# Expert weights in five buffers of 4 MB instead of ten of 2 MB, with the activation transposed ahead of the one-hot matrix

**Trace summary.** The page is one execution under the profiler, slowest core; times in us unless marked ns, Lnnn a source line. Parts: engine busy times, 40 slices in busy tenths (PEclk is TensorE's granted clock), DMA queues, the critical chain, the costliest instruction groups (busy, mean ns, idle before and its releaser), DMA issues.

```text
span 1241.9 us, 15506 instructions
## 1 busy us (share of the span) xinstructions
PE 1198.4 (96%) x6726; PEld 630.8 (51%) x6726; DVE 349.9 (28%) x657; ACT 298.7 (24%) x495; POOL 151.3 (12%) x57
## 2 busy tenths in 40 slices
PE   8999999999999999999999999999999999999996
PEld 8999899998333333333333333333334333333332
DVE  4757942375111211111211121111112111211113
ACT  5856444433111111111111111111111111111112
POOL 4553365752000000000000000000000000000000
PEclk9999999999899999999999999999999999999999
DMA  9955345657999999999999999999999999999994
GB/s 301 317 172 158 120 137 192 201 194 312 424 389 427 429 427 425 429 429 427 427 427 427 429 427 426 428 427 427 427 429 427 427 426 429 429 427 426 427 429 166
DMA packets 76630, 454.16 MB, mean 366 GB/s; under 512 B 5488, under 2 KB 50672, under 8 KB 51984
## 3 DMA queue, kind: packets, MB, share of 16 engines
q1 hardware_dynamic: 76560, 453.13, 89.7%
HBM read 452.07 MB, written 1.05 MB: 365 GB/s over the span
## 4 chain that ended last, share of the span: by engine, by line
PE 89%; DMA 4%; DVE 4%; ACT 2%; issue 1%; SPq 0%; DVEq 0%; ACTq 0%
PE ps L731 34%; PE ps L559 18%; PE ps L784 18%; PE ps L678 4%; DMA buffer<-in_w_gate_up 4%; PE ps L696 3%; PE ps L725 2%; PE ps L698 2%; PE ps L690 2%; ACT area_b L964 1%; PE ps L777 1%; PE ps L772 1%; DMA ring<-in_w_in 1%; DVE w_lo L1002 1%; PE ps L770 1%
## 5 line engine op out<-in xcount | busy, mean ns | idle before, releaser
L731 PE MATMUL ps<-buffer,area_b 128*64 128x512 f32 x2048 | 459.6, 595 | 2.2 <-DMA buffer<-in_w_gate_up 2.2
L731 PEld LDWEIGHTS ps<-buffer,area_b 128*64 128x64 f32 x2048 | 141.0, 137 | 288.4 <-issue 278.5
L784 PE MATMUL ps<-buffer,area_b 128*64 128x512 f32 x1024 | 229.4, 601 | 21.6 <-ACT area_b L964 21.6
L482 POOL TENSOR_TENSOR w_lo<-ring,w_hi 128x1024 fp32r<-128x1024 f32 x44 | 137.8, 3131 | 138.9 <-ACT w_hi L838 129.8
L784 PEld LDWEIGHTS ps<-buffer,area_b 128*64 128x64 f32 x1024 | 71.0, 138 | 158.2 <-issue 130.3
L559 PE MATMUL ps<-a_hi,w_hi 128*128 128x256 f32 x512 | 147.2, 287 | 3.1 <-DVE a_lo L1110 3.1
L559 PE MATMUL ps<-a_lo,w_hi 128*128 128x256 f32 x512 | 145.5, 284 | 0.0
L559 PE MATMUL ps<-a_hi,w_lo 128*128 128x256 f32 x512 | 145.4, 284 | 0.0
L1240 DVE TENSOR_SCALAR area_a<-ps 128x512 f32<-128x512 f32 x32 | 22.1, 692 | 433.5 <-PE ps L731 433.5
L1256 DVE SCALAR_TENSOR_TENSOR y_lo<-ps,w_slot,y_hi 128x512 fp32r<-128x512 f32 x64 | 48.0, 751 | 290.6 <-ACT y_hi L967 259.4
L838 ACT CAST w_hi<-ring 128x2048 fp32r<-128x2048 f32 x43 | 82.0, 1906 | 108.8 <-PE ps L559 108.7
(11 more groups left out here) (165 smaller groups left out, 1000.0 us busy)
## 6 DMA issues: line engine op xcount, KB each, us to landing
buffer<-in_w_gate_up SPq DMA_DIRECT2D x128, 2048.0 KB, 25.6
buffer<-in_w_down SPq DMA_DIRECT2D x64, 2048.0 KB, 26.3
ring<-in_w_in SPq DMA_DIRECT2D x32, 1024.0 KB, 6.6
ring<-in_w_conv_out SPq DMA_DIRECT2D x4, 1024.0 KB, 5.2
ring<-in_w_attn_out SPq DMA_DIRECT2D x4, 1024.0 KB, 5.1
ring<-in_w_out SPq DMA_DIRECT2D x4, 1024.0 KB, 5.2
h_tok<-in_x SPq DMA_DIRECT2D x2, 512.0 KB, 4.3
out_hidden<-area_a SPq DMA_DIRECT2D x4, 256.0 KB, 3.0
```

The lines of the kernel that those rows point to most:

```text
L482: pool.tensor_tensor(w_lo[:, n % AHEAD, UNIT // 2:], ring[:, n % RING, UNIT // 2:], w_hi[:, n % AHEAD, UNIT // 2:].bitcast(F32), ALU.subtr ...
L731: mm = pe.matmul(ps[h * SLOTS:(h + 1) * SLOTS, GATE + b, :], xg_t[:, 2 * (u % 2) + r2, (u // 2) * SLOTS:(u // 2 + 1) * SLOTS], buffer_of(i ...
L784: return pe.matmul(ps[h * SLOTS:(h + 1) * SLOTS, Y0 + n, :], act_t[:, r2, v * SLOTS:(v + 1) * SLOTS], buffer_of(it, GU_UNITS + v)[:, lo:lo ...
```

**Old kernel.**

- time, median of 3 (range): 1242.32 us (1242.03 to 1243.56)
- profiled execution, its time and its span: 1243.88 us, 1241.9 us
- TensorE matmul, busy: 1198.4 us (96%)
- VectorE, ScalarE, GpSimd busy: 349.9, 298.7, 151.3 us
- DMA moved: 454.16 MB, mean 366 GB/s
- chain that ended last, by engine: PE 89%, DMA 4%, DVE 4%, ACT 2%
- load of 2 MB, from issue to landing, median: 25.6 us (w_gate_up), 26.3 us (w_down)

**Computes.**

```python
logits = hn @ router_w + router_b            # 32 experts, the top 4 of each token are used
for e in range(32):                          # xb: the tokens that chose expert e
    gu = xb @ w_gate_up[e] + b_gate_up[e]    # w_gate_up[e]: 1024 x 2048
    gate = jnp.minimum(gu[:, :1024], 7.0)
    up = jnp.clip(gu[:, 1024:], -7.0, 7.0)
    act = (up + 1.0) * (gate * jax.nn.sigmoid(1.702 * gate))
    y = act @ w_down[e] + b_down[e]          # w_down[e]: 1024 x 1024
    h[tokens of e] += weight * y
out = rmsnorm(h)
```

**Modification.** The buffers become five of 4 MB in the same memory, each with 32 KB contiguous per partition. An expert has three units: two of w_gate_up with 512 input rows each (a partition holds four rows) and one of the whole w_down (eight rows per partition). The matmuls of gate and up now take as the first half of the columns those with bit 2 of their index clear and as the second half the others, in runs of four columns, so that the transposed activation fits the row order of w_down; the bias matmuls and the transposes of the gathered tokens follow. The first loads wait for other points of the mixer stage, because each buffer now covers twice the memory. TensorE transposes the activation ahead of the one-hot matrix, and ScalarE copies them in that order. In the last unit of gate and up the transposes of the next tokens stand between gate and up.

```diff
--- before.py
+++ after.py
@@ -68,13 +68,13 @@
 N_MIX = len(MIX_UNITS)
 ATTN_FROM = 3 * PER_GROUP
 
-BIG = 2 * UNIT
-GU_UNITS = 4
-DOWN_UNITS = 2
+BIG = 4 * UNIT
+GU_UNITS = 2
+DOWN_UNITS = 1
 EXPERT_UNITS = GU_UNITS + DOWN_UNITS
-BUFFERS = 10
-
-BUFFER_ORDER = (8, 2, 3, 0, 7, 1, 9, 6, 4, 5)
+BUFFERS = 5
+
+BUFFER_ORDER = (1, 0, 4, 2, 3)
 LAST_FIRST = (EXPERTS - 1) * EXPERT_UNITS
 GAIN_PLACE = (LAST_FIRST + EXPERT_UNITS) % BUFFERS
 PAD = -3.4e38
@@ -140,7 +140,7 @@
         buffers = [sb(f"buffer{i}", [P, BIG]) for i in range(BUFFERS)]
 
         def in_buffer(i, byte=0):
-            return arena + i * 4 * BIG + byte
+            return arena + i * 2 * BIG + byte
 
         ring = at("ring", in_buffer(0), [P, RING, UNIT])
         w_hi = at("w_hi", in_buffer(4), [P, AHEAD, UNIT], F32R)
@@ -153,9 +153,9 @@
         area_d = at("area_d", in_buffer(8), [P, 4 * SEQ + 12 * P])
         q_feat = at("q_feat", in_buffer(8, AREA_D), [P, PAIRS, SEQ])
         area_c = at("area_c", in_buffer(8, AREA_D + 4 * UNIT), [P, KC, SEQ + 2])
-        g_ffn = at("g_ffn", in_buffer(9, 4 * BIG - 4 * D), [P, D])
-        assert AREA_D + 4 * UNIT + 4 * KC * (SEQ + 2) <= 2 * 4 * BIG - 4 * D
-        g_fin = at("g_fin", in_buffer(BUFFER_ORDER[GAIN_PLACE]), [P, D])
+        g_ffn = at("g_ffn", in_buffer(9, 2 * BIG - 4 * D), [P, D])
+        assert AREA_D + 4 * UNIT + 4 * KC * (SEQ + 2) <= 2 * 2 * BIG - 4 * D
+        g_fin = at("g_fin", in_buffer(2 * BUFFER_ORDER[GAIN_PLACE]), [P, D])
 
         tab = sb("tab", [P, TABLE_COLS])
         h_tok = sb("h_tok", [P, TT, D])
@@ -400,12 +400,10 @@
             def load_expert_unit(it, e, u):
                 at = place(it, u)[0]
                 if u < GU_UNITS:
-                    src = w_gate_up[bass.ds(e, 1), u * 2 * P:(u + 1) * 2 * P, :].rearrange(
-                        "e (p r) n -> p (e r n)", r=2)
+                    src = w_gate_up[bass.ds(e, 1), u * 4 * P:(u + 1) * 4 * P, :].rearrange(
+                        "e (p r) n -> p (e r n)", r=4)
                 else:
-                    v = u - GU_UNITS
-                    src = w_down[bass.ds(e, 1), v * 4 * P:(v + 1) * 4 * P, :].rearrange(
-                        "e (p r) n -> p (e r n)", r=4)
+                    src = w_down[bass.ds(e, 1), :, :].rearrange("e (p r) n -> p (e r n)", r=KC)
                 sp.dma_start(buffer_of(it, u)[:], src).then_inc(buffer_in[at], 16)
 
             def wait_split(n):
@@ -420,29 +418,22 @@
                 def load_first(i):
                     load_expert_unit(0, 0, i) if i < EXPERT_UNITS else load_expert_unit(1, 1, i - EXPERT_UNITS)
 
+                wait_split(N_MIX - 5)
+                load_first(0)
+                sp.wait_ge(*taken(N_MIX - PER_GROUP - 1))
+                sp.dma_start(b_dn[0:EXPERTS, :], b_down).then_inc(bias_in, 16)
+                wait_split(N_MIX - 1)
+                load_first(1)
                 sp.wait_ge(attn_taken, PAIRS)
                 sp.wait_ge(a_hi_ready, KC + 1)
                 sp.wait_ge(a_lo_ready, 1)
-                load_first(0)
-                wait_split(N_MIX - 7)
-                load_first(1)
-                wait_split(N_MIX - 5)
-                load_first(2)
-                wait_split(N_MIX - 3)
-                load_first(3)
-                sp.wait_ge(unit_used, N_MIX - PER_GROUP)
-                load_first(4)
-                sp.wait_ge(*taken(N_MIX - PER_GROUP - 1))
-                sp.dma_start(b_dn[0:EXPERTS, :], b_down).then_inc(bias_in, 16)
-                wait_split(N_MIX - 1)
-                load_first(5)
                 sp.wait_ge(b_hi_ready, 8)
                 sp.wait_ge(b_lo_ready, 8)
                 sp.wait_ge(hg_ready, 4)
-                load_first(6)
+                load_first(2)
                 sp.wait_ge(unit_used, N_MIX)
-                for i in range(7, BUFFERS):
-                    load_first(i)
+                load_first(3)
+                load_first(4)
 
             def body(r, e):
                 it = r * EXPERTS + e
@@ -684,12 +675,9 @@
                 if isinstance(g, int) and g == 1:
                     keep_busy(BUSY_STEP)
                 pe.wait_ge(xg_ready, g)
-                for c in range(2):
-                    for r in range(2):
-                        k = 2 * c + r
-                        mm = pe.transpose(ps[:, XG_T, k * P:(k + 1) * P],
-                                          xg_sb[:, 2 * c * P:2 * (c + 1) * P].rearrange("q (p r) -> q r p", r=2)[:, r, :],
-                                          tb("ident"))
+                for r in range(4):
+                    mm = pe.transpose(ps[:, XG_T, r * P:(r + 1) * P],
+                                      xg_sb.rearrange("q (p r) -> q r p", r=4)[:, r, :], tb("ident"))
                 mm.then_inc(xg_flipped, 1)
 
             def scatter(t, n, restart=False):
@@ -720,42 +708,42 @@
                     pe.matmul(ps[:, GATE, 0:P], tb("ident"), tb("ident"), start=True, stop=True,
                               skip_group_check=True)
                 for b in range(2):
+                    rows = slice(b * 2 * EXPERTS, (b + 1) * 2 * EXPERTS)
+                    for q in range(2):
+                        for h in range(2):
+                            pe.matmul(ps[h * SLOTS:(h + 1) * SLOTS, GATE + b, q * COLS:(q + 1) * COLS],
+                                      pick[rows, q, :],
+                                      b_gu[rows, :].rearrange("p (a h c) -> p h a c", h=2, c=4)[:, h],
+                                      start=(q == 0), stop=False, skip_group_check=True)
+
+                def gate_up(u, r4, b):
+                    lo = r4 * 2 * D_FF + b * D_FF
+                    cols = buffer_of(it, u)[:, lo:lo + D_FF].rearrange("p (a h c) -> p h a c", h=2, c=4)
                     for h in range(2):
-                        rows = slice(b * 2 * EXPERTS, (b + 1) * 2 * EXPERTS)
-                        pe.matmul(ps[h * SLOTS:(h + 1) * SLOTS, GATE + b, :], pick[rows, h, :], b_gu[rows, :],
-                                  start=True, stop=False, skip_group_check=True)
-
-                def gate_up(u, r2, b):
-                    for h in range(2):
-                        lo = r2 * 2 * D_FF + b * D_FF + h * HALF
                         mm = pe.matmul(ps[h * SLOTS:(h + 1) * SLOTS, GATE + b, :],
-                                       xg_t[:, 2 * (u % 2) + r2, (u // 2) * SLOTS:(u // 2 + 1) * SLOTS],
-                                       buffer_of(it, u)[:, lo:lo + HALF],
-                                       start=False, stop=(u == GU_UNITS - 1 and r2 == 1), skip_group_check=True)
+                                       xg_t[:, r4, u * SLOTS:(u + 1) * SLOTS], cols[:, h],
+                                       start=False, stop=(u == GU_UNITS - 1 and r4 == 3), skip_group_check=True)
                     return mm
 
                 pe.wait_ge(xg_t_ready, g)
-                for u in range(GU_UNITS):
-                    wait_expert_unit(pe, it, u)
-                    if u < GU_UNITS - 1:
-                        for r2 in range(2):
-                            for b in range(2):
-                                mm = gate_up(u, r2, b)
-                    else:
-                        for b in range(2):
-                            for r2 in range(2):
-                                mm = gate_up(u, r2, b)
-                            if b == 0:
-                                mm.then_inc(gate_summed, 1)
-                    mm.then_inc(unit_used, 1)
-                    if u == 0 and first_expert:
+                wait_expert_unit(pe, it, 0)
+                for r4 in range(4):
+                    for b in range(2):
+                        mm = gate_up(0, r4, b)
+                    if r4 == 1 and first_expert:
                         flip_weights()
-                    if u == 1:
-                        if first_expert:
-                            pe.wait_ge(logit_step, 3)
-                        gather(g + 1, it)
-                    if u == 2:
-                        flip_gathered(g + 1)
+                mm.then_inc(unit_used, 1)
+                if first_expert:
+                    pe.wait_ge(logit_step, 3)
+                gather(g + 1, it)
+                wait_expert_unit(pe, it, 1)
+                for r4 in range(4):
+                    mm = gate_up(1, r4, 0)
+                mm.then_inc(gate_summed, 1)
+                flip_gathered(g + 1)
+                for r4 in range(4):
+                    mm = gate_up(1, r4, 1)
+                mm.then_inc(unit_used, 1)
 
                 if first_expert:
                     start_result()
@@ -764,6 +752,11 @@
                     for t in range(TT):
                         for n in range(2):
                             scatter(t, n)
+                pe.wait_ge(act_ready, it + 1)
+                for r2 in range(4):
+                    mm = pe.transpose(ps[:, ACT_T, r2 * P:(r2 + 1) * P],
```

(44 more changed lines are left out.)

**Predicted.** The prediction took the weight transfers' start, rate and end to bound the kernel: 9.8 - 2.3 - 7 + 2.5 = +3 us, giving 1245 us, within 1233 to 1254.

**Outcome.** Change in run time: +0.46%.

| | before | after |
|---|---|---|
| time, median (range) | 1243.63 us (1242.03 to 1245.9) | 1249.36 us (1248.83 to 1250.25) |
| ratio, 95% interval | | 1.0046 [1.0036, 1.0056] |
| span of the profiled execution | 1241.9 us | 1247.5 us |

The kernel is 5.7 us slower, 4.5 to 7.0 us by the interval.

The account below looks back on a forecast made before the run.

Parts of the forecast that it names:

- slower: Whole kernel: more than 0.2% slower than before, chance 0.45; faster by over 0.2% had 0.35, within 0.2% had 0.2.
- the transfers are the limit: Expert stage: weight transfers limit, so the 0.68 us TensorE waits per expert, 22 us in all, is mostly off the path.
- The start: First weight loads: 4.2 MB more remain at 300.41 us, 9.8 us, less 2.3 us for a closing gap at 340 to 350.
- The rate: Weight transfers: half as many packets and completions save 0.8% of about 915 us, 7 us.
- the prediction's rival: Weight transfers: a larger gain per packet, 2%, saves 18 us, net -8, kernel 1234 us; no separate chance given.
- The end: Last down block: all 7.1 us must follow the last bytes instead of some 5 us, about 2.5 us more.
- The strided operand: Gate and up matmuls: the strided moving operand costs nothing, since its columns and their count stay.

**Why the prediction was right, and where a step was off.**

The forecast was 1245 us, 3 us slower than before, within 1233 to 1254; measured were 1249.4 against 1243.6 us, 5.7 us slower (4.5 to 7.0). The direction held, but as a small remainder of larger terms that nearly cancel: the prediction gave "slower" a chance of 0.45 and no more, and a rate higher by another 0.4% would have turned the sign. So the direction owes something to luck.

**The cause, stated outright.** Transfers of weights limit the expert stage. With five buffers of 4 MB in place of ten of 2 MB they start later, and more work follows the last of them that TensorE waits for; together this costs more than their higher rate saves. With only its first loads issued as early as before, in halves, the changed kernel took 1243.2 us (ratio to before 0.9995), 6.3 us less. With only its last four experts loaded in halves it took 1246.3 us, 3.7 us less. With both it took 1239.9 us, 3.7 us faster than before. Against the two costs stands the higher rate: with every load issued as two of 2 MB it was lost, and the kernel took 1256.1 us, 6.5 us more.

**That the transfers are the limit** was the first step, and it held although 89% of the chain of waits before was TensorE. In the kernel before, the DMA engines were full from 360 us on, and TensorE caught up with them in the last experts. The new order of transposes, put alone into the kernel before, took 0.68 us of waiting per expert off TensorE, 22 us in all, and made the kernel 1.9 us faster (0.6 to 3.1). TensorE's waits for gate_up weights rose from 2.2 to 14.5 us in its place.

**The start**, put at 9.8 us late less 2.3 us of a gap that closes, 7.5 us, was right within what can be measured. By 360 us, 3.6 MB less had been moved, 8.4 us, of which 2.1 us are a mixer stage that happened to run later in that execution (next load at 302.48 instead of 300.41 us). Undoing it, with the first loads issued early in halves, brought 6.3 us, with some 1.7 us of uncertainty.

**The rate**, put at 0.8% and 7 us, was 431 against 428 GB/s, 0.7%, and 6.5 us by experiment (4.0 to 9.0). Between 400 and 1200 us the kernel after and the one with only the first loads split moved 344.6 and 344.7 MB; the kernel before and the one with every load issued as two moved 342.0 and 341.9 MB. What the prediction rested this term on was misread: it said that stretches of 1 KB packets reach 360 to 390 GB/s with the engines full. Those are peaks of less than half a microsecond; over 31 us with the engines full, the second slice of the page of before, it was 317 GB/s. A cost per packet worked out from 317 and 428 GB/s gives, as an estimate, 1.2% and 10.7 us, with which the sum would have been about 1 us faster instead of 3 us slower. The 0.8% was a guess that came out.

The Trainium skill, page "DMA: Bandwidth & Descriptors", section "Where 436 GB/s comes from", puts the ceiling of the SBUF ports at 435.2 GB/s; the trace agrees in that the means over 800 us, 428 and 431 GB/s, are near it and below it. By that figure no packet size could have saved more than 1.7%, an estimate, so the prediction's rival, a saving of 2%, was out of reach.

**The end was the step that missed.** The prediction took the last w_down bytes to be what the end waits for, and put the cost of having all eight rows of w_down in one unit at 2.5 us. But the matmuls with w_down waited for no transfer, before or after: what TensorE last waits for is the last unit of gate_up, and from there to the end of the matmuls with w_down it is now 18.2 us, where it was 14.6 us. The unit has 7.3 us of matmuls instead of 3.65, and the transposes of the next tokens (0.7 us), which stood ahead of the wait, now stand behind it; the new order of transposes saves 0.68 us. That makes 3.6 us. A mistake of the same kind came back in the experiments: with only that last unit in halves I expected 3.6 us and got 1.7 (0 to 3.6), of which the trace shows 1.0, since TensorE then ran from the landing of the 4 MB unit ahead of it. Only with the last four experts in halves did 3.7 us come back.

**The strided operand**, the weights of gate and up that TensorE now reads in runs of four columns with every second run left out, was taken as free, and it is: 596 ns for one matmul, 595 before. The Trainium skill, page "SBUF — State Buffer", the note on SBUF cachelines in section "Door 1: The DMA port swizzle (why `[64,N]` ≈ `[32,N]`)", says that full bandwidth wants at least two hits in each 16-byte line; the runs of four float32 here are 16 bytes, and the trace agrees. No run here used shorter runs.

**What stays open.** The terms as measured do not quite make up the times. The start is 6.3 us and about 0.5 us that the early halves leave (by 400 us they had moved 0.7 MB less than the kernel before, 1.6 us, of which 1.1 us are a later mixer stage). With the rate at 6.5 us and the end at 3.6 us the sum is 6.8 - 6.5 + 3.6 = 3.9 us, below the measured 4.5 to 7.0. And the kernel with both ends mended should be about 5.0 us faster than before: the rate's 6.5, less 0.8 for the halved experts, less the 0.5, less 0.2 because 14.8 us follow its last wait for weights and not 14.6. It is 3.7 us faster (2.6 to 4.9). The profiled executions of these two, whose mixer stages ended alike (next load at 300.41 and 300.02 us), differ by 5.4 us, 5.2 of them ahead of the last wait for weights, as the terms have it; but that of the mended kernel is 1.4 us below its own median. One or two microseconds are thus not accounted for; the start is uncertain by 1.7 us and the rate by 2.5, and no run aimed at the rest.

**What to carry to other kernels.**

Where transfers limit a stage, as they do here, look at both of its ends before making the buffers larger in the same memory. At the start a buffer can't be filled before all the memory under it is free, which cost 6.3 us here. At the end the work behind the last awaited landing is that of a whole unit, which cost 3.6 us. Both costs come from the first and the last loads alone, so the large transfers can be kept in the middle and the others split, which here turned 5.7 us slower into 3.7 us faster. Look for the last wait on a transfer in the timeline, not for the last transfer, and count what follows it.

**What the runs showed of the hardware.**

With the DMA engines full, contiguous runs of 16 KB per partition in loads of 2 MB gave 427 to 428 GB/s, and 32 KB in loads of 4 MB gave 431, in each case as the mean over the 800 us from 400 to 1200 us. Which of the two, the length of the runs or the size of the loads, makes the difference was not separated.

The mixer stage ends about 2 us apart from one execution to the next. TensorE's granted clock between 280 and 290 us was 1.00 (2.4 GHz) in the profile of the kernel before, where the next load went out at 300.41 us, and 0.84 in that of the kernel before with the new order of transposes, which is the same program up to there, where it went out at 302.88 us. In both, TensorE had been busy 8.2 of the 10 us ahead of that stretch. The row of each, the one with 1.00 first:

```profile
280.00:290.00 10.00, 9.64 (x81) 9.44 (x80) 7.57 (x6) 5.46 (x11) 6.14 (x2) 1.00 0.91 385
```

```profile
280.00:290.00 10.00, 10.00 (x74) 10.00 (x74) 5.41 (x4) 4.35 (x6) 3.44 (x1) 0.84 0.97 396
```

So a difference of 1 or 2 us between the spans of two single profiles of this kernel says nothing. The gains and losses of whole kernels above come from the ratios over many executions; only the 3.6 us of the end is read from timelines, from one event to another within the same execution.
